# Attention scores on a head's own 64 partitions, two heads in two PSUM banks, instead of zero-padded queries on 128

### What does this kernel compute?

```python
ATT_GROUPS = ((128, 1), (512, 4), (2048, 16))          # (window, dilation), 4 heads of 64 each

def dilated_band_attention(q, k, v, dil, n_step):      # q, k, v: (b, s, h, dh)
    ...
    qb = to_res(q).astype(jnp.float32)                 # (b, dil, blocks, 128, h, dh)
    kb = with_prev(to_res(k)).astype(jnp.float32)      # previous and current block: 256 keys
    vb = with_prev(to_res(v)).astype(jnp.float32)
    scores = jnp.einsum('brnqhd,brnkhd->brnhqk', qb, kb) * (dh ** -0.5)
    ...
    scores = jnp.where(mask[None, None, :, None], scores, -jnp.inf)
    lse = jax.nn.logsumexp(scores, axis=-1)
    o = jnp.einsum('brnhqk,brnkhd->brnqhd', jnp.exp(scores - lse[..., None]), vb)
```

### What does the change do?

For group 0 queries and keys are read where they lie. For groups 1 and 2 GpSimd packs the strided queries and now also the keys of a unit into `qz` and `kz`, all 128 partitions in one copy each. Every product takes 64 partitions, heads 0 and 2 the lower, 1 and 3 the upper; even heads write to bank 0, odd ones to bank 1, each with the previous and current block beside each other. VectorE masks by bank, with two operations for every unit; before it was one for a unit without a previous block. The zeroing of `qz` and the wait for it are gone.

```diff
-        qz = mb.put("qz", [P, 2, H, P])
+        qz = mb.put("qz", [P, 2, 2, P])
+        kz = mb.put("kz", [P, 2, 2, P])
...
-            def queries(u):
+            def side_by_side(u):
+
                 g, i, s = u // 8, u % 8 // 2, u % 2
...
+                if u >= 10:
+                    pool.wait_ge(sem("mm_score"), u if g == 1 and s == 0 or u == 16 else u - 1)
+                for n, (src, dst) in enumerate(((qgs[g % 2], qz), (kgs[g % 2], kz))):
+                    if u > 8 or n:
+                        pool.wait_ge(sem("qz_ready"), 2 * (u - 8) + n)
+                    if g == 1:
+                        src = src[:].rearrange("p c (b i r) -> p c b r i", b=2, r=4)[:, :, s, i:i + 1]
+                        dst = dst[:, s].unsqueeze(2)
                     else:
-                        src = qg[q].rearrange("p c (i r) -> p c r i", r=16)[:, :, 4 * i + 2 * s:4 * i + 2 * s + 2]
-                        dst = qz[q, s, hh::2].rearrange("p h (r i) -> p h r i", r=2)
+                        src = src[:].rearrange("p c (i r) -> p c r i", r=16)[:, :, 4 * i + 2 * s:4 * i + 2 * s + 2]
+                        dst = dst[:, s].rearrange("p c (r i) -> p c r i", r=2)
                     nc.gpsimd.tensor_copy(dst, src).then_inc(sem("qz_ready"), 1)
...
-                m = "cur2" if g == 2 else "cur"
-                nc.vector.scalar_tensor_tensor(
-                    sc[:, s, :, 1], bank[0][:].rearrange("p (h t) -> p h t", h=H), HD ** -0.5,
-                    C(m).unsqueeze(1).broadcast_to([P, H, P]), ALU.mult, ALU.add).then_inc(sem("a_masked"), 1)
-                if prev:
+                mask = C("cur2") if g == 2 else C("prev", 0, 2 * P) if prev else C("cur")
+                for hh in range(2):
+                    dst = sc[:, s, hh::2, half].rearrange("p h a t -> p h (a t)")
+                    raw = bank[hh][:].rearrange("p (h a t) -> p h a t", h=2, a=2)[:, :, half].rearrange("p h a t -> p h (a t)")
                     nc.vector.scalar_tensor_tensor(
-                        sc[:, s, :, 0], bank[1][:].rearrange("p (h t) -> p h t", h=H), HD ** -0.5,
-                        C("prev").unsqueeze(1).broadcast_to([P, H, P]), ALU.mult, ALU.add).then_inc(sem("a_masked"), 1)
-                else:
-                    dve.sem_inc(sem("a_masked"), 1)
+                        dst, raw, HD ** -0.5, mask.unsqueeze(1).broadcast_to([P, 2, 2 * P if prev else P]),
+                        ALU.mult, ALU.add).then_inc(sem("a_masked"), 1)
...
-                    nc.vector.memset(qz[:], 0.0).then_inc(sem("zeroed"), 1)
...
-                pe.wait_ge(sem("qz_ready"), 2 * u + 2)
...
+                if g:
+                    pe.wait_ge(sem("qz_ready"), 2 * (u - 8) + 2)
+
+                def queries(hh, c):
+                    if g:
+                        return qz[f[hh], s, c]
+                    return qg[f[hh], c, (2 * i + s) * P:(2 * i + s + 1) * P]
+
+                def keys(hh, c, back):
+                    if g:
+                        return kz[f[hh], s - back, c]
+                    return kg[f[hh], c, (2 * i + s - back) * P:(2 * i + s - back + 1) * P]
 
                 for back in (1, 0) if prev else (0,):
                     for h in range(H):
-                        out = bank[back][:, h * P:(h + 1) * P]
-                        if g:
-                            out = out.rearrange("p (r i) -> p r i", r=2 if g == 2 else 1)
-                        last = pe.matmul(out, qz[:, s, h], keys(h // 2, back), start=True, stop=True)
+                        at = (2 * (h // 2) + 1 - back) * P
+                        last = pe.matmul(bank[h % 2][:, at:at + P], queries(h % 2, h // 2), keys(h % 2, h // 2, back),
+                                         start=True, stop=True)
                 last.then_inc(sem("mm_score"), 1)
```

More of the change, by code:

```diff
@@ L147, in by_chunk @@
     return order
-ZEROED = ("sums", "shifts", "blocks", "blocks_turned", "state", "scaled", "queries", "history")
+ZEROED = ("sums", "shifts", "blocks", "blocks_turned", "state", "scaled", "history")
 SLOT = {
@@ L614, in load_group @@
                 else:
-                    sp.wait_ge(sem("qz_ready"), 16)
                     sp.wait_ge(sem("mm_att"), 8)
@@ new lines, in side_by_side @@
+                if u == 8:
+                    pool.wait_ge(sem("qg_loaded1"), 16)
+                    pool.wait_ge(sem("kv_loaded1"), 48)
+                    for n in range(2):
+                        pool.wait_ge(sem(f"stored{n}"), stored_before(B_GA, NT))
+                if u == 16:
+                    pool.wait_ge(sem("kv_loaded2"), 64)
+                if u >= 10:
[6 more added lines that the diff above has]
+                        dst = dst[:, s].unsqueeze(2)
+                    else:
+                        src = src[:].rearrange("p c (i r) -> p c r i", r=16)[:, :, 4 * i + 2 * s:4 * i + 2 * s + 2]
+                        dst = dst[:, s].rearrange("p c (r i) -> p c r i", r=2)
@@ L770, in queries @@
                     nc.gpsimd.tensor_copy(dst, src).then_inc(sem("qz_ready"), 1)
-            queries(0)
-            queries(1)
-            pool.wait_ge(sem("qz_ready"), 4)
             for s in range(2):
@@ L778, in _ @@
             pool.wait_ge(sem("w_split"), B_RO + 2)
-            for u in range(2, 8 * G):
-                queries(u)
-            pool.wait_ge(sem("qz_ready"), 16 * G)
+            for u in range(8, 8 * G):
+                side_by_side(u)
+            pool.wait_ge(sem("qz_ready"), 16 * (G - 1))
             ends = [P_RO + e for e in O_ENDS]
@@ L2261, in scores @@
             def scores(g, i, s):
-                u, prev, kg = 8 * g + 2 * i + s, has_previous(g, i, s), kgs[g % 2]
+                u, prev, qg, kg = 8 * g + 2 * i + s, has_previous(g, i, s), qgs[g % 2], kgs[g % 2]
                 if u in (0, 2, 8, 16):
@@ L2265, in scores @@
                     pe.wait_ge(sem(name), count)
+                if u == 2:
+                    pe.wait_ge(sem("qg_loaded0"), 16)
                 if u:
```

### What does the profiler show before the change?

The page is one execution under the profiler, slowest core; times in us unless marked ns, Lnnn a source line. Parts: engine busy times, 40 slices in busy tenths (PEclk is TensorE's granted clock), DMA queues, the critical chain, the costliest instruction groups (busy, mean ns, idle before and its releaser), DMA issues.

```text
span 1945.9 us, 31414 instructions
## 1 busy us (share of the span) xinstructions
PE 1873.5 (96%) x12463; PEld 1788.7 (92%) x12463; DVE 1048.2 (54%) x1285; ACT 477.6 (25%) x829; POOL 505.3 (26%) x318
## 2 busy tenths in 40 slices
PE   6999999999999989999988899999999999999998
PEld 5999999888999978888878899999999999999998
DVE  5978414777479856656668665544444454400000
ACT  4222224444131124433431222122122212100000
POOL 2222322222224320000102232223323322333332
PEclk9999999999999989999998899999999999999999
DMA  4122222444674683543553343333333231383231
GB/s 173 66 87 87 87 68 55 131 152 147 208 212 158 182 237 86 144 98 102 161 159 111 106 156 116 130 108 119 113 125 108 92 103 68 143 310 99 80 94 48
DMA packets 172496, 244.73 MB, mean 126 GB/s; under 512 B 60112, under 2 KB 129408, under 8 KB 171392
## 3 DMA queue, kind: packets, MB, share of 16 engines
q1 hardware_dynamic: 124744, 150.90, 24.9%
q10 hardware_dynamic: 47656, 92.46, 13.8%
HBM read 173.26 MB, written 88.87 MB: 135 GB/s over the span
## 4 chain that ended last, share of the span: by engine, by line
PE 86%; DVE 9%; issue 2%; ACT 1%; DMA 1%; ACTq 0%; DVEq 0%; SPq 0%; POOL 0%; POOLq 0%
PE bank L2039 52%; PE bank L2575 13%; PE bank L2123 4%; PE bank L2286 3%; PE bank L2145 2%; PE bank L2303 2%; PE bank L2494 2%; PE bank L2059 1%; DVE nsum L1364 1%; PE bank L2256 1%; PE bank L2391 1%; PE bank L2191 1%; DVE ob L1674 1%; DVE gq L1624 1%; PE bank L2239 1%
## 5 line engine op out<-in xcount | busy, mean ns | idle before, releaser
L2039 PE MATMUL bank<-ahi,whi 128*128 128x344 f32 x1776 | 574.9, 324 | 0.7 <-ACT vst L871 0.6
L2039 PE MATMUL bank<-ahi,wlo 128*128 128x344 f32 x1776 | 568.1, 320 | 0.0
L2039 PE MATMUL bank<-alo,whi 128*128 128x344 f32 x1776 | 567.5, 320 | 0.0
L734 POOL TENSOR_SCALAR whi<-wraw 128x1024 fp32r<-128x1024 f32 x130 | 152.4, 1172 | 1135.3 <-PE bank L2039 796.7
L2039 PEld LDWEIGHTS bank<-ahi,whi 128*128 128x128 f32 x1776 | 334.2, 188 | 10.8 <-issue 8.4
L2039 PEld LDWEIGHTS bank<-alo,whi 128*128 128x128 f32 x1776 | 334.2, 188 | 1.5 <-issue 1.4
L2039 PEld LDWEIGHTS bank<-ahi,wlo 128*128 128x128 f32 x1776 | 334.2, 188 | 0.0
L736 POOL TENSOR_TENSOR wlo<-wraw,whi 128x1024 fp32r<-128x1024 f32 x130 | 319.7, 2460 | 10.9
L1965 DVE TENSOR_TENSOR ug<-bank,nrs 128x344 f32<-128x344 f32 x132 | 68.0, 515 | 231.0 <-PE bank L2039 230.1
L2575 PE MATMUL bank<-hhi,whi 128*128 128x344 f32 x528 | 168.2, 320 | 1.7 <-DVE yst L2022 1.1
L2575 PE MATMUL bank<-hhi,wlo 128*128 128x344 f32 x528 | 167.9, 319 | 0.0
(11 more groups left out here) (331 smaller groups left out, 3144.2 us busy)
## 6 DMA issues: line engine op xcount, KB each, us to landing
wraw<-in_wst SPq DMA_DIRECT2D x136, 512.0 KB, 3.5
hloT<-hlo_st ACTq DMA_DIRECT2D x22, 516.0 KB, 2.7
hlo<-hloT ACTq DMA_DIRECT2D x22, 516.0 KB, 9.8
gT<-stage ACTq DMA_DIRECT2D x16, 516.0 KB, 3.7
nq<-nqs SPq DMA_DIRECT2D x16, 512.0 KB, 3.3
nq<-nq SPq DMA_DIRECT2D x16, 512.0 KB, 4.5
out_qkT<-stage ACTq DMA_DIRECT2D x12, 516.0 KB, 3.0
gring<-gT ACTq DMA_DIRECT2D x12, 516.0 KB, 4.3
```

The lines of the kernel that those rows point to most:

```text
L734: nc.gpsimd.tensor_scalar(whi[:, s], wraw[:, s], 1.0, 0.0, ALU.mult, ALU.add).then_inc(sem("w_hi"), 1)
L2039: last = pe.matmul(out[:, 0:PC], wpart[a][:, s, k], by[b][:, k, n * PC:(n + 1) * PC], start=(k == 0 and (a, b) == (0, 0)), stop=(k == KD - ...
```

### What were the times without the change?

| | |
|---|---|
| measured time | 1953.52 us (1951.54 to 1955.96) |
| span of the profiled execution | 1945.9 us |
| PE busy / DVE / ACT / POOL | 96% / 54% / 25% / 26% |
| chain that ended last, PE | 86% of the span, the score line L2286 3% |
| POOL copies to qz, L770 | 48, 26.7 us busy, 556 ns each |
| score products, L2286 | from 687.0 to 994.5 us of the span |

### Faster or slower?

The kernel now needs 1.4% less time.

The kernel with the change takes 1925.45 us (median of 4 runs, 1920.35 to 1929.89), beside 1952.53 us for the kernel before on the same chip: a ratio of 0.9862, 95% interval 0.9836 to 0.9887. The profiled executions have spans of 1945.9 us before and 1920.4 us after.

What follows compares the result with a forecast made beforehand. TensorE's in-order queue was taken to bound the interleaved attention and recurrence: 25 to 32 us off scores, zeroing and its 2.2 us wait gone, less 2 us masking and 3 us waits, about 26 us saved: 1927 us (8 in 10: 1916 to 1938).

Steps and rivals of the forecast that it cites:

- Scores of 64 us before: Score line on TensorE before the change: 11 units at 3.65 us plus 13 at 1.81 us, nearly all on the path.
- Scores falling to about half: Score products on TensorE: from about 228 ns an instruction to 115 to 139 ns, taking 25 to 32 us off.
- The halves do not overlap (the strongest way to slower): Score products: weights change every product, so scores keep 64 us and the kernel ends at about 1957 us; slower 0.03.
- Two us for the masking: VectorE's masking: thirteen units get two operations of 256 elements for one of 512, 0.15 us more each, 2 us.
- Some 3 us lost to new waits: Allowance for new waits, though the same TensorE work fills the wait from scores to exponentials: some 3 us lost.

### Why was the prediction right?

The prediction named the path, in-order work on TensorE, and forecast 1927 us (1916 to 1938); 1925.45 us was measured. The path was right, and so was the first half of the mechanism, that two heads on halves of the partitions run side by side. The second half, the packed keys, was not in it. That the sum came so near is in part luck: the scores' busy time fell by 33.1 us where 25 to 32 us were forecast, and more was lost on the way than the forecast allowed.

**The main cause.** The attention scores kept TensorE busy for 55.4 us and do so for 22.3 us with the change, and that work lay on the path. Two effects make it. First, groups 1 and 2 now read packed keys: with packing alone the kernel took 1930.58 us (0.9900 of the kernel before, 0.9866 to 0.9935), and eight score instructions of those groups fell from between 1.90 and 2.07 us to between 1.05 and 1.16 us. Second, two heads on 64 partitions each run at the same time: with the halves alone and the keys still strided it took 1932.72 us (0.9913, 0.9888 to 0.9939), and sixteen instructions of group 0 fell from 1.95 to 1.16 us. Each alone gave about 20 us of 27. The two do not add up, since both shorten the same scores of groups 1 and 2: these kept TensorE busy for 38.7 us before, for 21.3 us with packing alone, 21.9 us with halves alone and 13.2 us with both.

**Scores of 64 us before: wrong.** The prediction took 3.65 us for every unit with a previous block, from a row of the chain at 843 us, which is a unit of group 1. Seven of the eleven such units are in group 0. Six of them took 1.95 to 2.05 us, or 1.8 to 1.9 us until the next line starts; the seventh took 3.53 us in a stretch where the granted clock was 0.58. The work was 55.4 us. The step that failed is the use of one row for all of a line: one line held two kinds of instruction with the same shape, since the shape does not show the stride.

**Scores falling to about half: wrong, to two fifths.** The prediction took 228 ns as what an instruction of a product on 128 partitions costs, named weights that change at every product as the danger, and did not see the stride. With the keys packed and everything else as before an instruction takes 112 ns, on 128 partitions and with new weights each time. So neither weights nor partitions had set the 228 ns. The scores were left with 80 ns of busy time an instruction (22.3 us for 280), for 115 to 139 ns in the forecast. The Trainium skill, page "SBUF — State Buffer", in a note of the section "Door 1: The DMA port swizzle", says that accesses that each cross to a new 16-byte line pay a penalty, and that one may stride up to 4 fp32 for free. The trace agrees with a penalty, but here the stride of 4 fp32 pays it in full: one instruction followed the other after 226 to 227 ns in group 1 (stride 4) and after 217 to 219 ns in group 2 (stride 16), for 112 ns packed.

**The halves do not overlap (the strongest way to slower): did not happen.** In the trace two score instructions start 6 ns apart where they followed each other by 112 ns. The Trainium skill, page "TensorE: Matmul & The Clock Gate", Part 3 on packing small matmuls, says that products on different rows of the array run at the same time, with starts about 4 ns apart; the trace agrees, with 6 ns. The same page, section "Why this matters for your kernels", says that a single product on 32 rows takes as long as one on 128; here, on 64, the trace agrees, with 111 ns from one to the next in the same half, and with 58 ns for half the columns in a line that has one half only and starts its instructions one by one. Part 3 of that page also says that products keep strictly to the order of the program. With the heads in the order 0, 2, 1, 3, two on the same half behind each other, eight instructions still took 0.72 us and started in pairs, which does not fit a strict order; the trace does not name the heads, so this is inferred.

**Two us for the masking: too much, and small.** VectorE's operation of 512 elements took 0.69 us, two of 256 took 0.76 us together: 0.07 us for each of thirteen units, about 1 us.

**Some 3 us lost to new waits: too little, and not a new wait.** The scores' busy time fell by 33.1 us, the profiled span by 25.5 us. Of the difference, 5.2 us lie at one place. Step 0 of the recurrence became 5.9 us shorter, from 33.9 us (676.30 to the end of its last transposes at 710.19) to 28.0 us (677.76 to 705.79). About 1.35 us of that are its two units of scores (1.27 + 1.95 us before, 0.71 + 1.16 us after) and 2.2 us the wait for packed queries that is gone; most of the rest is TensorE's clock, which was granted at 0.66 in the 10 us behind that wait and at 1.00 with the change. Then TensorE waited 8.9 us for the operands of step 1, for which it had waited 3.7 us before:

```profile
709.10 1.09 PE L2294 MATMUL bank<-cst,sc 128*128 128x128 f32 x8
713.84 2.56 PE L2322 MATMUL bank<-tb,nq 128*128 128x128 f32 x16 [3.65 <-DMA nq<-nq]
```

```profile
704.70 1.09 PE L2292 MATMUL bank<-cst,sc 128*128 128x128 f32 x8
714.66 3.75 PE L2320 MATMUL bank<-tb,nq 128*128 128x128 f32 x16 [8.87 <-DMA nq<-nq]
```

The first two rows are the kernel before, the others the kernel after (start us, us, engine, line, operation, shapes, and in brackets the wait and what ended it). Step 1 began no earlier, so nothing of what step 0 gained came through. With the halves and strided keys the wait was 10.1 us, with the packing alone 3.3 us. The operands came at 714.7 us, for 713.8 before, since SyncE issues them behind 28 other transfers, one after the other with hardly a pause from 678 to 711 us:

```profile
696.26 2.73 SPq L658 DMA_DIRECT2D ao<-sso  x1
699.04 1.36 SPq L661 DMA_DIRECT2D ao<-snm  x2
...
706.22 3.79 SPq L602 DMA_DIRECT2D tb<-tb  x8
710.05 0.70 SPq L603 DMA_DIRECT2D nq<-nq  x1
```

These are the kernel after's SyncE issues (start us, us, line, operation). With eleven us of other issues moved behind these loads the wait was 0.16 us and the kernel took 1917.48 us, 8 us less by the medians and 5.3 us by the profiled spans; the intervals of the two ratios to the kernel before overlap, so the size is not settled. Behind this place most of the scores' saving came through: from the first scores of group 1 to the last scores of all it is 188.6 us before (804.4 to 993.0) and 167.9 us after (800.0 to 967.9), 20.7 us less. TensorE's busy time there fell by 20.4 us, from 181.35 to 160.98 us, and that of the score line alone by 24.3 us, from 36.84 to 12.54 us:

```profile
804.40:993.00 188.60, 181.35 (x1500) 159.55 (x1499) 116.82 (x181) 78.56 (x197) 17.67 (x28) 1.00 0.44 121
```

```profile
800.00:967.90 167.90, 160.98 (x1501) 138.16 (x1500) 117.96 (x192) 78.51 (x197) 17.73 (x28) 1.00 0.50 137
```

Both are rows of stretches, the first of the kernel before, the second of the kernel after: us, then busy us and instructions of PE, PEld, DVE, ACT, POOL, the granted clock, DMA share, GB/s. The packing by GpSimd stayed off the path: POOL is busy for 17.7 us in both, and TensorE's waits of this part are for VectorE and ScalarE, 6.4 us together.

### What carries over to other kernels?

Split a line of the profile by what its operands look like in memory before multiplying one row by the number of instructions: a strided fp32 operand of a matmul doubled its time here and shows in no shape. When a product uses only 64 of 128 partitions' worth of data, two of them on different halves into two banks cost little more than the time of one (here 1.16 us for sixteen instructions instead of 1.95). When a stage gets shorter, look at the first load that its successor waits for, and at what the queue issues ahead of it.

### What did the hardware show beyond this?

TensorE's granted clock fell to about half, 1.2 of 2.4 GHz, for stretches of some 10 us, and not only after a long wait. The stretches of the kernel after around the start of step 1 (columns as above):

```profile
697.00:714.60 17.60, 8.79 (x94) 7.72 (x93) 5.72 (x10) 3.76 (x11) 4.72 (x4) 0.88 0.95 283
714.60:724.90 10.30, 10.23 (x57) 9.81 (x58) 1.85 (x4) 1.20 (x2) 4.59 (x5) 0.54 0.61 152
```

Behind the 8.9 us wait the clock is 0.54, and the first products of step 1 take 3.75 us instead of the 1.95 us of step 0. In the kernel before it was 0.66 in the 10 us behind the 2.2 us wait for the packed queries, where the kernel after, without that wait, had 1.00; that is part of step 0's 5.9 us:

```profile
687.00:697.00 10.00, 9.21 (x62) 7.03 (x62) 4.70 (x8) 2.84 (x10) 0.70 (x2) 0.66 1.12 323
```

```profile
686.10:697.00 10.90, 9.81 (x99) 8.28 (x97) 5.03 (x11) 5.32 (x13) 0.00 (x0) 1.00 1.12 328
```

The first row is the kernel before, the second the kernel after. The kernel with the packing alone, which has the same 2.2 us wait, shows 0.66 behind it too. With the load for step 1 moved forward, and no single wait of TensorE above 0.81 us up to there, the clock still fell twice, to 0.56 at 731 us and to 0.53 at 810 us, though TensorE had been busy for 25.19 of the 27.30 us before the first fall and for 64.79 of the 67.10 us before the second. The kernel after has one such stretch between 686 and 968 us, that kernel two, so part of what the removed wait gave was given back. In the first stretch four lines of the chain took 3.01 + 3.41 + 1.81 + 2.01 us, which take 1.97 + 1.79 + 0.95 + 1.12 us one step later, 4.4 us less. What set these two off was not tried.
